# Scores two units ahead of the weighted sums in the attention stage of an eight-core encoder layer

## The edit

The scores of units 0 and 1 stand at the start of a head, and the scores of unit k + 2, in place of k + 1, ahead of the fill and of the weighted sum of unit k. The entry "rs" (the variance and reciprocal root of the previous head) stays behind the scores of unit 1. The fill is shared out by a quota that now reaches the whole at unit 16 (the sum of the shares of the first NU - 8 = 17 units) in place of unit 23. The number of score areas and all buffers stay.

```diff
     share = [1.0 if u[0] != "p" or u[2] else 2.5 for u in UNITS]
     share[NU - 5] = 2.5
-    out, done, at = [("S", h, 0)], 0, 0
+
+    out, done, at = [("S", h, 0), ("S", h, 1)], 0, 0
+    if h > 0:
+        out.append(("rs", h - 1))
     for k in range(NU):
-        if k + 1 < NU:
-            out.append(("S", h, k + 1))
-        if k == 0 and h > 0:
-            out.append(("rs", h - 1))
-        while at < len(fill) and (done < total * sum(share[:k + 1]) / sum(share[:NU - 1]) or k == NU - 1):
+        if k + 2 < NU:
+            out.append(("S", h, k + 2))
+        while at < len(fill) and (done < total * sum(share[:k + 1]) / sum(share[:NU - 8]) or k == NU - 1):
             out.append(fill[at][0])
             done += fill[at][1]
             at += 1
```

## The computation

```python
def _diff_attention(q, k, v, bias, mask, lam, g_subln, lambda_init):
    k2 = k.reshape(b, lk, DIFF_HEADS, 2, HALF_DIM)
    logits = (jnp.einsum('bqhmd,bkhmd->bhmqk', q, k2).astype(jnp.float32) * ATT_SCALE
              + bias[None, :, None].astype(jnp.float32))
    logits = jnp.where(mask, logits, NEG_INF)
    a = jax.nn.softmax(logits, axis=-1)
    wts = a[:, :, 0] - lam * a[:, :, 1]
    o = jnp.einsum('bhqk,bkhe->bqhe', wts.astype(v.dtype), v)
    o = _rmsnorm(o, g_subln, SUBLN_EPS) * (1.0 - lambda_init)
    return o.reshape(b, tq, ATTN_WIDTH)
```

## Where the time went without the edit

| | before |
|---|---|
| median of 3 runs | 2143.4 us (2141.34 to 2147.89) |
| profiled execution, its own time | 2141.6 us |
| its span | 2140.5 us |
| TensorE matmul busy | 1877.5 us (88%) |
| VectorE busy | 776.7 us (36%) |
| ScalarE busy | 481.2 us (22%) |
| GpSimd busy | 192.1 us (9%) |

### One profiled run, no edit

One profiled execution on the slowest core, in us unless ns is written; L12 is line 12 of the kernel. 1 busy time (PEld: TensorE's weight loads), 2 busy tenths in 40 slices (PEclk: granted clock), 3 DMA queues, 4 the chain that ended last, 5 costly groups with the idle time before them and its releaser, 6 DMA issues.

```text
span 2140.5 us, 38056 instructions; the slowest of 8 cores (2119.5 to 2140.5 us)
## 1 busy us (share of the span) xinstructions
PE 1877.5 (88%) x14834; PEld 1152.6 (54%) x15016; DVE 776.7 (36%) x1522; ACT 481.2 (22%) x764; POOL 192.1 (9%) x242
## 2 busy tenths in 40 slices
PE   1458599999999997698699999999999999999995
PEld 1334277677667766587645454544444454545442
DVE  2733422443344343322511414152332515143258
ACT  2722124444444444300510000000000000000004
POOL 0010111211121111100000000000000000000000
PEclk9999799999999998899799999999999999999998
DMA  6754384764666455695063554355355345435204
GB/s 165 240 52 47 33 96 57 82 72 51 78 70 66 62 65 152 124 144 67 1 118 45 74 79 60 59 79 67 53 79 79 47 73 79 57 63 79 40 1 177
DMA packets 278198, 167.77 MB, mean 78 GB/s; under 512 B 137905, under 2 KB 266929, under 8 KB 273144
## 3 DMA queue, kind: packets, MB, share of 16 engines
q0 software_dynamic: 248368, 114.06, 42.9%
q1 hardware_dynamic: 29656, 51.26, 7.8%
HBM read 257.89 MB, written 21.45 MB: 130 GB/s over the span
## 4 chain that ended last, share of the span: by engine, by line
PE 80%; DVE 7%; issue 4%; DMA 4%; ACT 4%; DVEq 0%; another core or an unknown queue 0%; SPq 0%; ACTq 0%; POOLq 0%
PE score L696 16%; PE score L699 16%; PE bank L715 14%; PE bank L515 8%; PE bank L666 3%; PE score L666 3%; PE bank L499 3%; PE bank L598 3%; PE score L561 2%; DMA xs<-xin 2%; PE score L430 2%; PE bank L489 2%; PE bank L430 2%; PE bank L625 1%; DVE hres L1197 1%
## 5 line engine op out<-in xcount | busy, mean ns | idle before, releaser
L696 PE MATMUL score<-n2T,wgu 128*128 128x512 bf16 (+1 forms) x2078 | 362.2, 325 | 5.0 <-issue 1.9
L699 PE MATMUL score<-n2T,wgu 128*128 128x512 bf16 (+1 forms) x2068 | 362.3, 325 | 2.3
L715 PE MATMUL bank<-wd,actT 128*128 128x512 bf16 x1551 | 342.5, 379 | 12.8 <-DVE hres L1197 7.3
L1173 DVE TENSOR_TENSOR actT<-score,sgt 128x512 bf16<-128x512 f32 x132 | 73.7, 558 | 620.5 <-ACT sgt L891 620.5
L1197 DVE TENSOR_TENSOR hres<-bank,hres 128x512 f32<-128x512 f32 x396 | 271.3, 691 | 69.8 <-PE bank L715 69.1
L696 PEld LDWEIGHTS score<-n2T,wgu 128*128 128x128 bf16 x2112 | 178.5, 98 | 175.1 <-issue 3.8
L699 PEld LDWEIGHTS score<-n2T,wgu 128*128 128x128 bf16 x2112 | 178.9, 98 | 166.2
L891 ACT ACTIVATE sgt<-score 128x512 f32<-128x512 f32 x132 | 64.7, 490 | 903.1 <-PE score L699 903.1
L715 PEld LDWEIGHTS bank<-wd,actT 128*128 128x128 bf16 x1584 | 153.8, 98 | 198.4 <-issue 14.9
L837 ACT ACTIVATE pt<-score,cols 128x1024 bf16<-128x1024 f32 x128 | 141.5, 1113 | 212.0 <-PE score L561 115.1
L515 PE MATMUL bank<-w,xO 128*128 128x128 bf16 x2048 | 128.4, 219 | 9.4 <-ACT kst L811 6.6
(11 more groups left out here) (222 smaller groups left out, 1727.5 us busy)
## 6 DMA issues: line engine op xcount, KB each, us to landing
wgu<-w_gate POOLq DMA_DIRECT2D x22, 1024.0 KB, 9.4
wgu<-w_up POOLq DMA_DIRECT2D x22, 1024.0 KB, 13.6
wd<-w_down POOLq DMA_DIRECT2D x11, 2048.0 KB, 12.8
xs<-xin SPq DMA_DIRECT2D x17, 1024.0 KB, 7.8
w<-w_in POOLq DMA_DIRECT2D x32, 512.0 KB, 7.7
y<-hres SPq DMA_DIRECT2D x9, 1024.0 KB, 3.9
ktm<-ck POOLq DMA_DIRECT2D x16, 512.0 KB, 7.0
vc<-cv POOLq DMA_DIRECT2D x16, 512.0 KB, 9.9
```

The source lines that it names most:

```text
L696: mm = pe.matmul(bkf(bA)[:, 0:n], lhsT=wgu[pair % 2][:, c, 0, sub * 128:(sub + 1) * 128], rhs=n2T[:, c, c0:c0 + n], start=(c == 0), stop=( ...
L699: mm = pe.matmul(bkf(bB)[:, 0:n], lhsT=wgu[pair % 2][:, c, 1, sub * 128:(sub + 1) * 128], rhs=n2T[:, c, c0:c0 + n], start=(c == 0), stop=( ...
L715: mm = pe.matmul(bkf(b), lhsT=actT[g % 2][:, i, tt * 128:(tt + 1) * 128], rhs=wd[g % 2][:, i, cb * 512:(cb + 1) * 512], start=(i == 0), st ...
L1173: dve.tensor_tensor(out=actT[g % 2][:, i, c0:c0 + n], in0=bkf(b)[:, 0:n], in1=sgt[k[0] % 2][:, 0:n], op=ALU.mult).then_inc(free[b], 1)
```

## Measured

Run time went up by 4.9%.

The changed kernel is slower by 4.9%: its time is 1.0487 times that of the kernel before, 95% interval 1.0436 to 1.0539. Its undisturbed runs took 2243.2, 2244.7, 2245.6 and 2261.5 us, against a median of 2143.9 us before; in two more runs one die ran at a lower clock (2382.8 and 2464.8 us), and they are left out of the ratio. The forecast was 2162 us with a range of 2146 to 2177: the direction was right, the size more than five times too small (18.6 us forecast over the 2143.4 us median, some 104 us measured).

The account below looks back on a forecast made before the run. The prediction took TensorE's own work plus its waits as the bound (70 of 75 us busy in a head with projections). Its terms, 20 + 1.5 + 11 - 5 - 5, gave 22 us slower, rounded down to 2162 us, range 2146 to 2177.

Parts of the forecast that it names:

- Slower, since the third scores now wait for the first exponential: Head boundary: S2 needs unit 0's score area, so TensorE idles 3.3 us more; six boundaries give 20 us.
- The 1.5 us for head 0: Start of head 0: the wait of the third scores for the first exponential, put at about 1.5 us.
- Waits in the last units of a head: Units 17 to 24, without projections: 0.8 us for an exponential, 0.8 for an output bank; seven heads, 11 us.
- new quota: Tail of a head: projections used up after unit 16 instead of 23, leaving waits of 11 us over seven heads.
- No other new wait: Whole attention stage: new waits counted only at head boundaries, in head 0 and in tails; no term for late copies.
- About 5 us given back in the last head, from the longer lead: Last head, 62 us with 37 busy: exponentials start earlier and the last unit's wait shrinks, about 5 us gained.
- The waits for differences at the start of a head: Early units: denser projections hide most waits for a difference, 0.9 us a head, about 5 us gained in all.
- The sum: Whole kernel: 20 + 1.5 + 11 - 5 - 5 = 22 us slower, rounded down to 2162 us.
- The rival, that the longer lead would offset all and end at 2138: Fewer staging-copy stalls and some 12 us in the last head offset the boundary wait; 2138 us; chance of faster 0.12.

## Afterwards

### Why the direction was right and the size wrong

The main cause: the change moved entries in a fixed order that all engines share. In heads 1 to 6 TensorE now waits 3.3 to 3.7 us for the first exponential, ahead of the third scores, and 5.2 to 5.7 us for a query copy that ScalarE makes late; its clock falls to 1.2 GHz at both. The fill, packed into fewer units, waits for more of its copies. A head lasts 91.3 us in place of 75.7. Of the 15.6 us, 10.7 are idle time and 5.4 the same work at a lower clock, in a head read through both traces (15.4 against 4.7 us idle, 76.1 against 70.7 busy, 16.1 in all). By undoing one part at a time: moving the third scores back behind the first fill took 43 us off 2243; moving exponentials behind the query copies on ScalarE alone took 40 us off; both together took 73; and the old quota on top (fill spread up to unit 23 in heads 0 to 6) took another 42, to 2128.2 us, 0.67% faster than the kernel before. That last kernel still has scores two units ahead, save for the third scores of a head: the order of the fill and of the copies, and not the lead as such, is what costs.

Point by point:

- *Slower, since the third scores now wait for the first exponential.* Right, and the wait was well sized: 3.3 us forecast, 3.3 to 3.7 measured in heads 1 to 6. But it was priced as idle time alone, 20 us for six heads. The clock then stays at the low level for 6.8 us in the head read, while projections run (3.62 us for eight query matmuls in place of 1.89), and undoing this one placement gave back 43 us. The 1.5 us for head 0 had the wrong wait: there the third scores don't wait, a query copy holds TensorE for 5.0 us, and 6 us are lost. The profile before shows a granted clock of 0.86 in the last head, where TensorE idles often, and 1.00 in heads 1 to 6; the forecast read this row and didn't ask what 3.3 us of new idle time would do to the stretch behind it.
- *Waits in the last units of a head, 1.6 us each, 11 us in all.* The two waits named were there: 0.9 us for the exponential of the last prompt unit and 0.9 us for the difference that holds the output bank. The term "new quota" was still mis-sized, 11 us for what measured 42 us with the rest mended and 67 us with the quota alone. Two things were left out. The fill now comes in larger blocks, and its two output banks wait for their copies (query and K/V copies hold TensorE for 6.8 us of a head with the new quota and 2.5 with the old one, both with the third scores and the exponentials moved back). And where the lead is one unit, weighted sums in the units without fill wait for exponentials, 3.9 us in the head read.
- *No other new wait: the sum has no term for a copy that comes late.* This step failed, and so did the low clock left out above and the size of the quota term. The forecast moved the scores in TensorE's order, and didn't move their exponentials and bias adds in the orders of ScalarE and VectorE, though one list sets all of them. The exponential of unit 4 came to stand ahead of the copy of the second group of queries. It waits for a bias add, which waits behind two differences of about 2 us each, so the copy starts 4.0 us after its matmuls, where it started 0.1 us after them before, and TensorE waits 5.3 us for the bank. Reordering ScalarE alone cut this to 1.4 us and the time by 40 us. The Trainium skill, "PSUM — Partial Sum Buffer", section "Engine vs sequencer instructions", says that the queues of ScalarE, VectorE and GpSimd are strict FIFO; the trace agrees, with ScalarE idle for 4.63 us ahead of that exponential, and for the last 3.0 of them a filled bank stood ready for the copy behind it.
- *About 5 us given back in the last head, from the longer lead.* Right: 58.1 us became 53.1. With the quota alone it stays at 58.1, and with the lead (the old quota in heads 0 to 6, the new one in the last) it is 52.9. The waits for differences at the start of a head were to give back 5 us more; the 0.9 us per head did go in the changed kernel.
- *The sum.* Its terms make 22 us, so 2166; it was rounded down to 2162 because waits might overlap ones already there. The measured loss is some 104 us, and no such saving shows in it. The direction came from two placements that were seen, priced at 20 of 43 us and at 11 of 42; the copy's 40 us were not in the sum.
- *The rival, that the longer lead would offset all and end at 2138.* It doesn't happen in this order. The gain that it names exists, but needs the order mended on both engines and the old quota: 2128.2 us, with 9.4 us gained in the last head and 0.9 in each of heads 1 to 6 (74.8 us).

What stays open: how the 43 and 40 us divide exactly between waiting and clock. The windows give 5.4 us a head as extra busy time in the changed kernel. The nearest there is to a test at equal order are two heads of the kernel with both placements undone and the new quota: 79.8 us at a granted clock of 1.00, and 83.6 us with 7.2 us at the low level, 3.1 us of the difference as busy time. No run held the clock at 1.00 with waits of 3.3 and 5.3 us in place.

### What to carry to other kernels

When one list sets the order of several in-order engines, move an entry through every engine's order before pricing it: look on each for what now stands behind it, and ask what that holds (here a PSUM bank that TensorE needed). Fill that keeps TensorE busy is worth most where the other engines' chains are longest, so the scores that need the first exponential should not stand ahead of the first fill. And fill should not be packed more densely than the copies can empty its banks: with the clock at 1.00 in both, a head took 79.8 us with the packed fill and 74.7 with the spread one. And price a new idle stretch of some 3 us on TensorE with the work behind it at half clock, if a stage of the same profile shows such a fall after idling.

### What was not expected of the hardware

Two idle stretches of 3.3 and 5.3 us in a head, on an engine that is busy for over 80% of it, were enough for 6.8 us near the 1.2 GHz level behind each (granted clock 0.58 and 0.57). Each stretch went with its wait: with the third scores moved back only the later one is left in heads 1 to 6, and with the exponentials moved back on ScalarE only the earlier one. In the kernel before, whose longest wait in the heads from 455 to 753 us is 1.4 us, heads 1 to 6 show a granted clock of 1.00 throughout. Between the two it is not settled by the wait alone: with the third scores and the exponentials moved back and the new quota kept, a wait of 2.0 us for a query copy has 3.6 us at the low level behind it in one head (711.8 us on core 0), and waits of 2.0 us at the same place in two other heads (467.4 and 630.8 us) have none. What makes the difference stays open.
